# A hybrid decoder layer on eight cores: rope's query rows packed by transfers, squares moved between engines, and weight loads in another order

### What is the reference?

```python
h = rms_norm(x, norm_mix)                      # x: (8, 2048, 1024) f32
q_a, k_a, v_a, q_r, f_r, i_r, g_r = split(h @ w_in)   # 512, 128, 128, 4 x 512 columns
q_a, k_a = partial_rotary(q_a), partial_rotary(k_a)   # 8 and 2 heads of 64; the first 16 of 64 dims
A = sliding_window_attention(q_a, k_a, v_a)    # window 128, a learned sink per head
R = hgrn2_chunkwise(q_r, f_r, i_r)             # 4 heads, chunks of 64, a 128 x 128 state per head
R = rms_norm_head(R) * silu(g_r)
x = x + concat(rms_norm(A), R) @ w_out
x = x + CrossAttn(rms_norm(x), rms_norm(mem))  # 4 heads of 256, 256 memory tokens
x = x + (silu(gate) * up) @ w_down             # from rms_norm(x) @ w_gate_up, hidden 2816
y = rms_norm(x)
```

### What was edited?

- The projection unit "qr" is gone, in all four groups. Its 16 rows of each head are now copied out of the query tile by four strided transfers (pack), rotated, and put back by four transfers. The swap matmul stands behind the four f and q units of the even half, and the three VectorE operations stand between the state updates of the second head.
- 40 squares of x for five norms go from GpSimd to ScalarE, in halves before and behind the softmax sum's logarithm and exponential. The squares of the memory go from ScalarE to GpSimd.
- GpSimd loads units 6 and 7 of each half's list ahead of its copies of the recurrent state (carry). At the end of the mixing layer, the weights of the cross attention's output product ("xo") are loaded ahead of the state copies of heads 14 and 15, two of them into a buffer of their own.
- In half 1 the norm of the next group goes ahead of the recurrent output's gate on VectorE and ahead of the sine tables and squares on ScalarE.
- The slots that "qr" leaves are empty in halves 1 and 3; half 5 takes two output units from half 6. Half 7 mixes its slots in another order.
- The second group's x is loaded (2 x 1024 KB) between the pack and the return of the first group's rows.

```diff
XNORM = {2: ("n2", 1), 5: ("n2", 2), 8: ("n2", 3), 10: ("n3", 0), 14: ("n3", 1)}
-QKV = ["k", "v", "qr", "q0", "q1", "q2", "q3"]
+
+XSQ = {n: [(tag, g, c) for c in range(4 * k, 4 * k + 4)]
+       for tag, g, n0 in (("n2", 1, 0), ("n2", 2, 2), ("n2", 3, 5), ("n3", 0, 8), ("n3", 1, 12)) for k, n in ((0, n0), (1, n0 + 1))}
+QKV = ["k", "v", "q0", "q1", "q2", "q3"]
...
     if hi == 7:
-        return v + [("xa", h) for h in range(4)] + [("wout", 2, m) for m in range(4)]
+        xa, wo = [("xa", h) for h in range(4)], [("wout", 2, m) for m in range(4)]
+        return [v[0], xa[0], wo[0], v[1], xa[1], wo[1], xa[2], wo[2], xa[3], wo[3]]
     if hi == 0:
...
     if k == 0:
-        return [("wout", g - 2, m) for m in range(8)] + v
+        return [("wout", g - 2, m) for m in range(2 if g == 3 else 0, 8)] + v + ([None] * 2 if g == 3 else [])
     q = [(x, g + 1) for x in QKV]
-    return v + q[0:3] + [None] + q[3:7]
+    return v + q[0:2] + [("wout", 1, m) if g == 2 else None for m in range(2)] + q[2:6]
...
         pb = P.dense(("swap", x, g))
-        pe.wait_ge(*T["act_copy"].at(("qc", x, g)))
+        if x == "k":
+            pe.wait_ge(*T["act_copy"].at(("qc", x, g)))
+        else:
+            for hh in range(4):
+                pe.wait_ge(*T["in_qp%d" % hh].at(g))
         pe.wait_ge(*PS[pb].take(("swap", x, g)))
...
     def mem_sums():
-        pe.wait_ge(*T["act_sq"].at("mem"))
+        pe.wait_ge(*T["pool_sq"].at("mem"))
         pe.wait_ge(*PS[3].take(("mem", 0)))
...
         hg("q", b)
+        if hi % 2 == 0:
+            swap("qr", hi // 2)
         half_sums(hi, [3])
...
-    def mem_squares(ks):
-        act.wait_ge(*T["in_mem"].at(0))
-        for k in ks:
-            act.activation(out=M.MQ[:, 2 * k:2 * k + 2, :], in_=M.MEMX[:, 2 * k:2 * k + 2, :], func=AF.Square).then_inc(*T["act_sq"].tick("mem"))
+    def x_square(tag, g, c):
+
+        first = {("n2", 1): ("n2", 0, 6 + c % 2) if c < 2 else ("n1", 0, c + 4) if c < 4 else None}
+        square(tag, g, c, 8, M.X[g][:, c, :], T["dve_x"].at(("wout" if tag == "n2" else "xo", g, c)), after=first.get((tag, g)))
...
             norm_root(*SUMS[hi])
+            hg_o2(c)
         if hi % 2 == 1 and hi < 7:
             sin_tables(hi // 2 + 1)
-        if hi > 0:
+        if hi > 1:
             hg_o2(c)
...
         swa_exp(n1, 1)
-        if hi == 1:
-            mem_squares(range(2))
         slot(hi, 6)
...
             hg_root(c)
-        if hi == 1:
-            mem_squares(range(2, 4))
         slot(hi, 7)
...
             x_exp(n + 1)
+        for tag, g, c in XSQ.get(n, [])[0:2]:
+            x_square(tag, g, c)
         act.wait_ge(*PS[3].full(("xd", n)))
...
         P.den.fill(("xd", n), T["act_r"])
+        for tag, g, c in XSQ.get(n, [])[2:]:
+            x_square(tag, g, c)
         if n in XSUMS:
...
+    def rope_q(g, step):
+
+        t, sb = T["dve_rope"], P.bank["swap", "qr", g]
+        if step == 0:
+            for hh in range(4):
+                dve.wait_ge(*T["in_qp%d" % hh].at(g))
             dve.wait_ge(*t.at(("k", g)))
...
+            dve.tensor_tensor(out=M.T1[:, :], in0=M.QC[0][:, :], in1=M.COS[:, :], op=ALU.mult).then_inc(*t.tick())
+        elif step == 1:
+            dve.wait_ge(*PS[sb].full(("swap", "qr", g)))
+            dve.tensor_tensor(out=M.T2[:, :], in0=M.PS[sb][:, :], in1=M.SIN[:, :], op=ALU.mult).then_inc(*t.tick(("t2", "qr", g)))
+            PS[sb].back(("swap", "qr", g), t)
+        else:
+            dve.wait_ge(*t.at(("t2", "qr", g)))
+            dve.tensor_tensor(out=M.QC[0][:, :], in0=M.T1[:, :], in1=M.T2[:, :], op=ALU.add).then_inc(*t.tick(("qr", g)))
...
                     att_scale(hi - 2, k)
+                if hi % 2 == 0 and k < 3:
+                    rope_q(hi // 2, k)
+            if hi == 1:
+                half_norm(hi, ALL[0:4])
             hg_og(c)
-        if hi == 1:
-            half_norm(hi, ALL)
+            if hi == 1:
+                half_norm(hi, ALL[4:8])
         hg_scan(a)
...
+    def mem_squares():
+        pool.wait_ge(*T["in_mem"].at(0))
+        for k in range(4):
+            pool.tensor_tensor(out=M.MQ[:, 2 * k:2 * k + 2, :], in0=M.MEMX[:, 2 * k:2 * k + 2, :], in1=M.MEMX[:, 2 * k:2 * k + 2, :],
+                               op=ALU.mult).then_inc(*T["pool_sq"].tick("mem"))
+
...
             hg_states(d)
+        for key in lst[6:8]:
+            load(key)
         if hi > 0:
...
             hg_carry(d)
-        for key in lst[6:10]:
+        if hi == 1:
+            mem_squares()
+        for key in lst[8:10]:
             load(key)
...
         load(("wout", 2, m))
-    hg_states(14)
     for u in range(2):
         load(("xo", u))
+    pool.wait_ge(*P.qa.take("xw", 3))
+    for u in (6, 7):
+        load(("xo", u))
+    hg_states(14)
+    for u in range(2, 6):
+        load(("xo", u))
     hg_states(15)
-    for u in range(2, 8):
-        load(("xo", u))
-    for m in range(6):
+    for m in range(8):
         load(("wout", 3, m))
-
-    def squares(tag, g, name, after=None):
-        for c in range(8):
-            pool.wait_ge(*T["dve_x"].at((name, g, c)))
-            pool.wait_ge(*P.nq[c].take((tag, g, c), after(c) if after else None))
-            pool.tensor_tensor(out=M.NQ[c][:, :], in0=M.X[g][:, c, :], in1=M.X[g][:, c, :], op=ALU.mult).then_inc(*T["pool_sq"].tick())
-            P.nq[c].fill((tag, g, c), T["pool_sq"])
-
-    pool.wait_ge(*T["dve_mix"].at(("att", 3, 3)))
-    squares("n2", 1, "wout", lambda c: ("n2", 0, 6 + c % 2) if c < 2 else ("n1", 0, c + 4) if c < 4 else None)
-    for m in range(6, 8):
-        load(("wout", 3, m))
-    squares("n2", 2, "wout")
-    squares("n2", 3, "wout")
     for v in range(6):
         load(("ffn", v))
-    squares("n3", 0, "xo")
-    squares("n3", 1, "xo")
     for v in range(6, len(FFN_UNITS)):
...
-    def rope_rows(g):
+    def key_rows(g):
...
+
+    def pack_rows(g):
+
+        for hh in range(4):
+            sp.wait_ge(*T["act_copy"].at(("q%d" % hh, g)))
+            sp.wait_ge(*T["in_qr%d" % hh].at(g - 1))
+            sp.dma_start(out=M.QC[0][hh:128:4, :], in_=M.QA[0:128:4, hh, :]).then_inc(*T["in_qp%d" % hh].tick(g))
+
+    def back_rows(g):
+
...
         for hh in range(4):
-            sp.wait_ge(*T["act_copy"].at(("q%d" % hh, g)))
             sp.dma_start(out=M.QA[0:128:4, hh, :], in_=M.QC[0][hh:128:4, :]).then_inc(*T["in_qr%d" % hh].tick(g))
...
     pos_load(0)
-    rope_rows(0)
-    pos_load(1)
+    key_rows(0)
+    pack_rows(0)
     sp.wait_ge(*P.w[slot_of(("hg", "q", 1))].full(("hg", "q", 1)))
...
         x_load("1", 1, 1, k)
+    back_rows(0)
+    pos_load(1)
     sp.wait_ge(*T["dve_h"].at(("n1", 7, 0)))
...
         x_load("2", 2, 2, k)
-    rope_rows(1)
+    key_rows(1)
+    pack_rows(1)
+    back_rows(1)
     pos_load(2)
...
         x_load("0r", 0, 0, k)
-    rope_rows(2)
+    key_rows(2)
+    pack_rows(2)
+    back_rows(2)
     pos_load(3)
...
         x_load("2r", 2, 2, k)
-    rope_rows(3)
+    key_rows(3)
+    pack_rows(3)
+    back_rows(3)
     x_load("3", 3, 3, 0)
```

More of the change, by code:

```diff
@@ L28 @@
 U_XO = 54
-U_QR = 62
-U_FFN = 63
+U_FFN = 62
 def _ffn_units():
@@ L206, in _alloc @@
     M.XVT = at("XVT", O_MIX, [128, 8, MEM], BF16)
+    M.XW = at("XW", O_QKV, [128, 2, 1024], BF16)
     M.XE = [[at("XE%d%d" % (i, k), O_QKV + 4096 + 2048 * i + 1024 * k, [128, G], BF16) for k in range(2)] for i in range(2)]
@@ L269, in _ring @@
 def _ring():
-    lst = [(x, 0) for x in QKV[0:6]]
+    lst = [(x, 0) for x in QKV]
     for hi in range(NHALF):
         lst += ring_units(hi)
-    return lst + [("wout", 2, m) for m in range(4, 8)] + [("xo", u) for u in range(8)] + [("wout", 3, m) for m in range(8)]
+    return lst + [("wout", 2, m) for m in range(4, 8)] + [("xo", u) for u in range(6)] + [("wout", 3, m) for m in range(8)]
 RINGPOS = {key: RING0 + i % 6 for i, key in enumerate(_ring())}
@@ L285, in slot_of @@
         return 8 * (key[2] // 2) + 2 * KIND[key[1]] + key[2] % 2
-    if key == ("q3", 0):
-        return slot_of(("hg", "g", 3))
+    if key in (("xo", 6), ("xo", 7)):
+        return NSLOT + key[1] - 6
     if key in RINGPOS:
@@ L302, in unit_of @@
     if kind in QKV:
-        return {"k": U_KA, "v": U_VA, "qr": U_QR, "q0": U_QA, "q1": U_QA + 1, "q2": U_QA + 2, "q3": U_QA + 3}[kind]
+        return {"k": U_KA, "v": U_VA, "q0": U_QA, "q1": U_QA + 1, "q2": U_QA + 2, "q3": U_QA + 3}[kind]
     return {"wout": U_WO, "kv": U_KV, "xq": U_XQ, "xo": U_XO, "ffn": U_FFN}[kind] + key[-1]
@@ L319, in __init__ @@
             self.T[name] = Tally(nc, name, book)
-        for name in ["in_prm", "in_cst", "in_pos", "in_mem", "out_y", "in_kr", "in_qr0", "in_qr1", "in_qr2", "in_qr3", "out_kv", "in_xk", "in_xv"] + ["in_x0%d" % c for c in range(8)] + ["in_x%s%d" % (s, k) for s in ("1", "0r", "2", "3s", "2r", "3") for k in range(2)]:
```

(55 more changed lines are left out.)

### What did one profiled run look like?

How to read it: one execution, slowest core, us unless ns; L and a number is a source line. 1 busy time by engine, 2 the same in 40 slices (tenths; PEclk the granted TensorE clock), 3 DMA queues, 4 the chain that set the end, 5 groups by cost and what they waited for, 6 DMA issues and landing times.

```text
span 1021.2 us, 17262 instructions; the slowest of 8 cores (1012.8 to 1021.2 us)
## 1 busy us (share of the span) xinstructions
PE 947.9 (93%) x5270; PEld 459.4 (45%) x5270; DVE 498.7 (49%) x840; ACT 410.8 (40%) x731; POOL 237.9 (23%) x379
## 2 busy tenths in 40 slices
PE   3987889999999877899999999999999999999996
PEld 0544465446446432344444444444444444444444
DVE  4256477687676856556664312243121243212377
ACT  4477876877878633233345111100111100111243
POOL 4052263453453334443302000000000100000000
PEclk9987999999999988899999999999999999999998
DMA  7992558715532755030026422222122231000026
GB/s 152 182 219 84 78 86 211 167 29 138 121 53 54 145 100 88 1 62 2 1 42 90 76 42 42 43 37 30 28 41 42 43 44 29 1 1 1 1 102 229
DMA packets 41559, 74.89 MB, mean 73 GB/s; under 512 B 3968, under 2 KB 9856, under 8 KB 41344
## 3 DMA queue, kind: packets, MB, share of 16 engines
q0 software_dynamic: 25488, 45.82, 28.9%
q1 hardware_dynamic: 15984, 27.96, 8.3%
HBM read 109.48 MB, written 9.44 MB: 116 GB/s over the span
## 4 chain that ended last, share of the span: by engine, by line
PE 84%; DVE 5%; issue 4%; ACT 3%; DMA 3%; SPq 1%; POOL 0%; ACTq 0%; DVEq 0%; POOLq 0%
PE PS L906 30%; PE PS L487 15%; PE PS L433 11%; PE PS L575 5%; PE PS L789 5%; PE PS L876 4%; PE PS L446 3%; DMA W<-wu 2%; PE PS L409 2%; DVE X L1672 1%; DVE REC L1439 1%; PE PS L697 1%; PE PS L679 1%; DMA T<-pos 1%; PE PS L803 1%
## 5 line engine op out<-in xcount | busy, mean ns | idle before, releaser
L906 PE MATMUL PS<-HTF,W 128*128 128x512 bf16 x1408 | 304.9, 379 | 0.7 <-DVE HTF L1294 0.7
L906 PEld LDWEIGHTS PS<-HTF,W 128*128 128x128 bf16 x1408 | 137.7, 98 | 167.2 <-issue 1.4
L1692 POOL DMA_DIRECT2D W<-wu x176 | 94.7, 549 | 423.2 <-PE PS L906 174.3
L1259 ACT ACTIVATE GS<-PS 128x512 f32<-128x512 f32 x88 | 52.6, 598 | 345.5 <-PE PS L906 345.4
L1645 DVE TENSOR_TENSOR HID<-PS,GS 128x512 bf16<-128x512 f32 x88 | 60.9, 692 | 232.7 <-PE PS L906 232.2
L433 PE MATMUL PS<-H,W 128*128 128x512 bf16 x576 | 141.2, 388 | 10.7 <-DVE H L1294 9.1
L1381 DVE TENSOR_TENSOR X<-PS,X 128x512 f32<-128x512 f32 x96 | 66.2, 690 | 90.6 <-PE PS L487 59.2
L487 PE MATMUL PS<-HID,W 128*128 128x512 bf16 x480 | 103.9, 379 | 0.0
L433 PEld LDWEIGHTS PS<-H,W 128*128 128x128 bf16 x576 | 54.1, 99 | 76.9 <-issue 23.3
L487 PEld LDWEIGHTS PS<-HID,W 128*128 128x128 bf16 x480 | 47.0, 98 | 56.6
L1714 POOL TENSOR_SCALAR SGB<-ST,LG 128x128 bf16<-128x128 f32 x112 | 46.4, 414 | 91.5 <-DVE ST L1417 75.9
(11 more groups left out here) (135 smaller groups left out, 1088.6 us busy)
## 6 DMA issues: line engine op xcount, KB each, us to landing
W<-wu POOLq DMA_DIRECT2D x160, 256.0 KB, 6.2
X<-xT SPq DMA_DIRECT2D x12, 1024.0 KB, 10.9
yT<-X SPq DMA_DIRECT2D x6, 1024.0 KB, 4.2
W<-wu POOLq DMA_DIRECT2D x16, 224.0 KB, 3.3
X<-xT SPq DMA_DIRECT2D x8, 256.0 KB, 8.1
yT<-X SPq DMA_DIRECT2D x8, 256.0 KB, 2.4
T<-pos SPq DMA_DIRECT2D x4, 256.0 KB, 6.3
MEMX<-memT SPq DMA_DIRECT2D x1, 1024.0 KB, 36.1
```

What stands on the lines that cost most here:

```text
L906: mm = pe.matmul(M.PS[pb][:, :], lhsT=w[:, c * 128:(c + 1) * 128], rhs=M.HTF[g][:, c, :], start=c == 0, stop=c == 7)
L1259: act.activation(out=M.GS[pair % 2][:, :], in_=M.PS[pa][:, :], func=AF.Silu).then_inc(*T["act_gate"].tick())
L1692: pool.dma_start(out=M.W[:, s, 0:n], in_=M.wu[unit_of(key), :, 0:n]).then_inc(*T["w%d" % s].tick())
```

### What were the times without the change?

| what | value |
|---|---|
| median time, 8 cores | 1022.04 us |
| profiled execution: its own time; span of its slowest core | 1022.33 us; 1021.2 us |
| span, all cores | 1012.8 to 1021.2 us |
| busy TensorE, VectorE, ScalarE, GpSimd | 947.9, 498.7, 410.8, 237.9 us |
| TensorE busy from 26 to 100 us, from 330 to 400 us, from 600 to 1000 us | 63.44 of 74, 52.62 of 70, 399.80 of 400 us |
| granted clock of TensorE in the same stretches | 0.86, 0.91, 1.00 |
| from 390 to 400 us: VectorE, GpSimd | 8.70 us in 1 instruction, 8.74 us in 10 |
| GpSimd's squares of x, 128x512 f32, 40 of them | 1167 ns each |

### What was predicted before the run?

TensorE was taken to bound the kernel where the change acts; 21 us of gains (its removed work and its waits) against 8 us of losses gave 1022 - 21 + 8 = 1009 us, range 1001 to 1018 us.

### Did it help?

The kernel now needs 1.5% more time.

The changed kernel takes 1037.23 us (median of 4 runs, 1036.85 to 1037.98) against 1022.14 us before (median of 4; the 1022.04 us ahead of the prediction are three of them): a ratio of 1.0149, 95% interval 1.0132 to 1.0167. It is 15 us slower, where 1009 us and a range of 1001 to 1018 us were forecast. Now and then an execution takes some per cent longer, with a lower granted clock on the cores of one die; every time from here on is the median of a kernel's other executions (counting all, the kernel with the projection unit in all groups stands at 1006.4 us instead of 1005.2).

The account below looks back on a forecast made before the run.

Parts of the forecast that it names:

- removed work: All four groups: four "qr" projection units less, at 1.73 us each, give back 6.9 us of TensorE's work.
- new losses: Half 0's stall of 5 to 8 us plus 1 us each in halves 1 and 3, together 8 us.
- gains from the other edits: Last recurrent output 5 us, output weights about 4, memory's squares 3, norm and fewer clock dips 2.
- one stall of 5 to 8 us in half 0: Before half 0's first scores: TensorE waits for the rows' way back, queued behind two 1024 KB x loads, 5 to 8 us.
- 1 us for each of two empty slots: Halves 1 and 3: one more empty slot between scores and their use costs 1 us each.
- the strongest way to a slower kernel: Round trip stalls TensorE before all four groups' first scores, 7 us each: 28 against 21, about 1029 us; slower by over 0.2%: 0.06.
- The three waits: TensorE waits 7.5 us for cross attention's output weights, 5.2 for the last recurrent output; memory's squares hold its sum 3.0.
- the memory's squares and the norm: Squares early on GpSimd give 3 us; half 1's norm moved forward, with fewer clock dips, may give 2 us.
- the last recurrent output and the output weights: Squares on ScalarE free VectorE's slowed multiplication, 5 us; cross attention's output weights loaded ahead of state copies, about 4 us.

### Why was the prediction wrong?

**The main cause is the packing of the query rows by transfers, which costs 32 us.** The mixing layer runs in halves 0 to 7, two for each group of 512 tokens, and every group packs its rows once. With the projection unit for those rows put back in all four groups, and everything else of the change kept, the kernel took 1005.2 us against 1037.2 us. The other edits together make it 17.6 us faster than the kernel before; the packing turns that into a loss of 15. The forecast had 6.9 us of removed work against 8 us of new losses, so that the packing came out at 1 us, and 14 us of gains from the other edits. The step that failed is the 8 us: the losses were put at one stall of 5 to 8 us in half 0 (the stretch ahead of the first scores) and 1 us for each of two empty slots, and at nothing for the transfers' round trip in groups 2 to 4.

**Removed work, forecast 6.9 us.** Four units of 8 matmuls, 1.73 us each, are gone; the price of a unit was read rightly from a row of back-to-back units (12.10 us for seven). That the removal would shorten the kernel by as much was wrong in halves 1 and 3. There the unit stood between the scores and their use and covered ScalarE's exponential. With the slot filled again by 8 matmuls whose result is unused, these halves were 1.4 and 1.6 us shorter than with it empty, and the granted clock was 0.93 and 1.00 in them instead of 0.86 and 0.96 (core 0). Half 5 holds two output units in place of the projection unit, and half 6 two fewer; together the two halves have one unit less than with the projection unit and should have been 1.7 us shorter, and were 3.2 us longer.

**The stall in half 0, forecast 5 to 8 us, was 16.4 us.** This step failed first. The mechanism was named: pack, swap, rotate and way back stand between the last query unit and the first scores, and the way back queues behind 2 x 1024 KB of x. The size was wrong: 11 us of TensorE's own work and a stall of 5 to 8 us allow 16 to 19 us from the last query unit to the first scores, and 26 us went by (36.2 to 62.1 us), with 9.5 us of work in them. It was taken from the median landing of the 12 x loads over the whole kernel (10.9 us). The two of this stretch landed in 22.2 us in the kernel before, where a row of that kernel's trace could have shown it, and the four small transfers into the query tile in 6.2 us. In the changed kernel the pack took 6.3 us and the way back 15.2 us. With the x load issued behind the rows the way back took 6.4 us, the wait fell to 8.0 us, and the kernel took 1029.5 us. The Trainium skill, DMA: Bandwidth & Descriptors, section on queues, rings and completion order, says that each transfer engine takes the descriptors of a ring in order; the trace agrees, 15.2 us behind the x load and 6.4 us ahead of it for the same 32 KB transfers. The unit put back in the first group alone gave 1026.0 us, so this stall is worth 11 us in the end.

**Groups 2 to 4, forecast as 1 us for each of two empty slots.** This is the larger miss, some 21 us: with the unit back in the first group alone the kernel was still 20.8 us above the one with the unit in all four (1026.0 against 1005.2 us), by 4.3, 5.1, 1.3, 2.8 and 3.6 us in halves 1 to 5. The prediction gave the round trip of these groups only as the strongest way to a slower kernel, at 7 us for each group. It was not that size either: the waits for the way back are 7.3 us for the three together with the unit back in the first group alone, and 5.9 us in the changed kernel. The rest shows in the trace as small delays beside it, each against the kernel with the unit in all groups, on the slowest core of either: waits for exponentials (5.6 us against 2.4), for masks (3.9 against 2.2) and for banks that the rotation frees late (3.1 against 1.0). In halves 1 and 3, where the slot is empty, the granted clock is lower too: 0.86 and 0.96 where the kernel with the unit has 0.92 and 1.00 (core 0; in half 4 both have 1.00), and in the changed kernel one unit behind such a gap took 3.17 us instead of 1.89. In half 1 the memory's squares, moved to GpSimd, now start beside VectorE's norm: four of its multiplications took 5.20 us beside them, and 2.77 us ahead of them. With the unit in all groups the same squares started after the norm (four multiplications 2.73 us), and half 1 was 3.7 us shorter than in the changed kernel. The four waits are some 14 us more in sum; how they, the clock and the squares add up to 21 us no run here separates, so of these groups the loss is shown and its division is open.

**Half 7, not forecast.** The new slot order was described and not costed. With the old order alone put back the kernel took 1030.9 us, 6.3 us less, and half 7 went from 53.1 to 45.9 us (44.1 in the kernel before). The order costs as much without the packing: half 7 takes 51.4 us with the unit in all groups. The mixed order puts output units into the half's busiest stretch of VectorE, where two norm multiplications take 6.10 us beside GpSimd's gates (3.02 us in the kernel before), and TensorE waits 3.1 us for a bank behind them.

**The other gains, forecast 14 us** (21 with the removed work). These held. The three waits they were read from are gone. With the unit in all groups half 1, where 5 us were counted for the memory's squares and the norm, was 6.6 us shorter than before (46.0 against 52.6), and the rest of the span behind half 7, where 9 us were counted for the last recurrent output and the output weights, was 17.3 us shorter. Half 7's loss of 7 us is taken from that, and 17.6 us are left. Only one of these gains was measured by itself: with the squares of x back on GpSimd the kernel took 1046.7 us, 9.4 us more, against the 5 us counted, and one VectorE multiplication lasted 8652 ns where it lasts 682 ns otherwise. That the 17.6 us come near the 14 is in part luck, since a gain behind half 7 that was put too low and half 7's uncounted loss offset each other.

The failure in one sentence: gains were taken from measured waits, and the loss was guessed for half 0 and two empty slots, though the edit changed a chain that every group runs through.

### What carries over to other kernels?

Where a piece of work is replaced by a transfer out and one back, write down the whole new chain (last producer, issue, landing, operation, issue, landing, first consumer) for every place it occurs, with landings read from the same stretch of the trace, and look at what sits ahead of it in its queue. A unit of the bottleneck engine that stands between a producer and its consumer is cover: removing it gives back its time only if something else fills the place, and a new gap can cost the clock of the next unit as well. Bundled edits hide each other: here a gain of some 17 us was shipped with a loss of 32. By these runs the packing and half 7's slot order should both go back; the two together were not measured.

### What did the runs show of the hardware?

Where both engines ran instructions that read two tensors from on-chip memory, GpSimd held VectorE up. A float32 multiplication of 128x512 that takes 682 ns lasted 8652 ns beside a row of eight GpSimd multiplications (8.02 us), although by the profile it had started 0.08 us ahead of them. The timeline of half 5 of the kernel after shows the same for two mask multiplications in bf16, which take 0.7 to 0.9 us as a pair elsewhere:

```profile
278.67 5.41 DVE L1468 TENSOR_TENSOR PT<-E,CB 128x512 bf16<-128x512 bf16 x2 [0.35 <-ACT E L1062]
284.01 1.28 DVE L1403 TENSOR_TENSOR X<-PS,X 128x512 f32<-128x512 f32 x2
...
278.53 1.26 POOL L1717 TENSOR_TENSOR KT<-TH,EN 128x512 bf16<-128x512 f32 x1
279.77 1.25 POOL L1722 TENSOR_TENSOR QT<-SQ,LG 128x512 bf16<-128x512 f32 x1
280.99 1.25 POOL L1717 TENSOR_TENSOR KT<-TH,EN 128x512 bf16<-128x512 f32 x1
282.21 1.25 POOL L1722 TENSOR_TENSOR QT<-SQ,LG 128x512 bf16<-128x512 f32 x1
```

VectorE stands until GpSimd's four operations are over (283.5 us), while these stay at 1.25 us each. Elsewhere GpSimd slows as well, but less: its four squares of the memory took 5.80 us beside VectorE's norm in half 1, and 4.39 us in the kernel with the unit in all groups, where VectorE ran a pair of mask multiplications beside them. VectorE is the one that pays, and here it feeds TensorE. The Trainium skill, GPSIMD Engine Reference, section on specifications, says that GpSimd shares its memory interfaces with VectorE and that they contend where VectorE has two inputs from that memory; the traces agree, and give the size: up to 8.0 us on one instruction (8652 against 682 ns). One operation that reads one of its inputs from the matmul banks ran in 0.74 us in the middle of such a row, in half 1 of the kernel after on core 0:

```profile
88.35 2.77 DVE L1294 SCALAR_TENSOR_TENSOR H<-X,PRM,NR 128x512 bf16<-128x512 f32 x4 [2.17 <-ACT NR L946]
91.04 0.74 DVE L1441 SCALAR_TENSOR_TENSOR SG<-PS,PRM,SG 128x512 f32<-128x512 f32 x1
91.70 5.20 DVE L1294 SCALAR_TENSOR_TENSOR H<-X,PRM,NR 128x512 bf16<-128x512 f32 x4
...
90.55 5.80 POOL L1746 TENSOR_TENSOR MQ<-MEMX 128x512 bf16<-128x512 f32 x4
```
